# Query projection with both halves of 36 tokens in one stationary operand, in a hybrid decoder step on eight cores

## The chip, the cores and the metric

The kernel runs on one Trainium2 chip, the same program on all 8 cores, each with its own 36 query tokens (32 of the prompt, 4 of one decoding sequence). The metric is the device time of the slowest core in microseconds (us).

## What is computed

One layer of a decoder with a differential attention group and a convolution group. Every core needs, for its tokens, the columns q, k, v and u of one input projection, then attention over 272 prompt keys or 2,052 paged keys, a convolution, an output projection and an MLP:

```
z = rms_norm(x, attn_norm[l]) @ w_in[l]
q = z[..., :D_ATTN].reshape(b, L, 2 * N_HEADS, HEAD_DIM)
...
u = z[..., 3 * D_ATTN:]
return rms_norm(q, q_norm[l]), rms_norm(k, k_norm[l]), v, u
```

Everything is float32. TensorE works in fp32r, so each factor is split in a high part (rounded) and a low part (the rest), and a product is taken as hi·hi + lo·hi + hi·lo.

## The kernel before

**Weights as a stream.** All weights of the layer, 184 chunks of 128x2048 (1,024 KB), pass through a ring of 7 buffers, `raw`, in one fixed order: 8 chunks of W_q, 16 of W_u (the convolution group), 8 of W_k, 8 of W_v, 16 of W_out, 128 of the MLP. SyncE issues the transfer of chunk i when `w_used` says that TensorE is done with chunk i - 7. ScalarE rounds each chunk to `w_hi` (function `hi`, L817), which has 3 buffers, so the cast of chunk i waits until chunk i - 3 is used. VectorE writes the rest in place as `w_lo` (function `lo`, L1054). TensorE then multiplies. ScalarE and VectorE work two chunks ahead of TensorE. All orders are written by hand.

**Activations.** `x_raw` comes in four transfers. ScalarE scales and rounds its 16 tiles (`round_x`, L827), VectorE takes the rest of each (`rest_x`, L1059): tile kt of `a` holds high and low part of 276 tokens, the core's own 36 first, then 30 tokens before them that the convolution needs, then the remaining ones. GpSimd squares `x_raw` meanwhile (L285 to L293). VectorE's order at the start is 4 `rest_x`, `lo(0)`, 4 `rest_x`, `lo(1)`, 8 `rest_x`, and then one `lo` per chunk.

**Narrow stage** (`narrow`, chunks 0 to 23, L358 to L360). The tokens are the stationary operand (66 columns: 36 own and 30 before), the weights move past, 512 columns at a time, and 16 tiles of the contraction are summed in one bank of `acc`. Three matmuls per tile: hi tokens with `w_hi`, lo tokens with `w_hi`, hi tokens with `w_lo`; 4 tiles are in a chunk, so 12 matmuls per chunk. Four chunks make a block of 512 output columns. Chunks 0 to 7 are the two blocks of q (of the 66 rows only 36 are used), chunks 8 to 23 the four blocks of u. Behind each block ScalarE copies the sums to `z_row` (`copy_rows`, L878), TensorE turns them with four transposes (`turn_narrow`, L370; it stands behind the first chunk of the next block), and VectorE scales them into q or u (`take_narrow`, L1067). Behind chunk 3 TensorE also sums the squares of x over the partitions, from which ScalarE makes `rstd` (L821, L823) between its casts of chunks 6 and 7.

**Wide stage** (`wide`, chunks 24 to 39): weights stationary, 276 tokens moving, 48 matmuls per chunk, with the paged keys turned and scored in between. Then the output projection (chunks 40 to 55) and the MLP, which already use a stationary operand with high and low part of 36 tokens side by side (72 columns, `o_op`, `x2_op`, `h_op`) and add the two halves of the result with a matmul against `eyes`, stacked unit matrices (`turn_up`, L745).

Of the kernel before, what the change touches and what calls it, by code (L numbers as in the profile page):

```python
# [21 lines left out]
F32 = mybir.dt.float32  # L22
# [6 lines left out]
P = 128  # L29
# [4 lines left out]
N_META, SEQ, N_SEQ, DEC = 16, 256, 8, 4  # L34
T_P = N_META + SEQ
D = 2048
KT = D // P
N_H, HD = 8, 64
D_ATTN = D_CONV = 1024
TAPS = 31  # L40
PRE = TAPS - 1
D_FF = 8192
N_PAGES, PAGE = 16, 128
# [5 lines left out]
NO = OWN + DEC  # L49
NU = NO + PRE  # L50
T = T_P + DEC
# [4 lines left out]
BLK = 512  # L56
KC = CW // BLK
Q_B, U_B, K_B, V_B = 2, 4, 2, 2
# [15 lines left out]
RAW, HI, AHEAD = 7, 3, 2  # L74
# [9 lines left out]
N_CST = 0  # L84
for _name, _n in (("g_attn", KT), ("g_mlp", KT), ("dw_b", 8), ("ln_g", 8), ("ln_b", 8), ("g_sub", 1), ("g_q", 1),
                  ("g_k", 1), ("lam_q", 2), ("lam_k", 2), ("lane", 1), ("pos", 32), ("neg", 32), ("valid", PRE),
                  ("head_ones", P), ("eye", P), ("ones", P), ("eps", 1),
                  ("taps", 8 * TAPS), ("state", 8 * PRE), ("causal", T), ("new_mask", DEC), ("eyes", NO),
                  ("eye_two", 2 * NO)):
    _C[_name] = slice(N_CST, N_CST + _n)  # L90
    N_CST += _n
# [4 lines left out]
def build_step(nc, x_t, x_own, w_all, cst_in, pages_in, cache_k, cache_v, k_out, v_out, ext_out, y_out):  # L96
    ctx = ExitStack()
    with ctx:
        def sb(name, shape, dt=F32):
            return ctx.enter_context(nc.sbuf_tensor(name, shape, dt))  # L100

        def aliased(*layouts):

            made = []
            for group in layouts[:-1]:
                with ExitStack() as part:
                    made.append([part.enter_context(nc.sbuf_tensor(*g)) for g in group])
            made.append([sb(*g) for g in layouts[-1]])
            return made

        def sem(name):
            return ctx.enter_context(nc.semaphore(name))
# [3 lines left out]
        c = {name: cst[:, s] for name, s in _C.items()}  # L116
        (raw,), (w_lo,) = aliased([("raw", [P, RAW, CW], F32)], [("w_lo", [P, RAW, CW], F32R)])
        w_hi = sb("w_hi", [P, HI, CW], F32R)
# [19 lines left out]
            [("u", [P, 16, NU], F32), ("u_tanh", [P, 8, NU], F32), ("prod", [P, 2, OWN, TAPS], F32)],  # L138
            [("v_t", [P, 4, T], F32), ("v_nat", [P, 3, D_ATTN], F32)])

        (z_row,), (att_t,) = aliased([("z_row", [NU, 2, BLK], F32)], [("att_t", [P, N_PAGES, 4, 16], F32)])
        rstd = sb("rstd", [P, T])
        tmp = sb("tmp", [P, 4, T])
        q = sb("q", [P, N_H, NO])
# [7 lines left out]
        o_op = sb("o_op", [P, KT, 2, NO], F32R)  # L152
# [26 lines left out]
        acc = ctx.enter_context(nc.psum_tensor("acc", [P, 4, 512], F32))  # L179
        aux = ctx.enter_context(nc.psum_tensor("aux", [P, 4, 512], F32))  # L180
# [7 lines left out]
        last_in = [sem(f"last_in{nb}") for nb in range(4)]  # L188
        own_in = sem("own_in")
        hi_ok, lo_ok, w_used = sem("hi_ok"), sem("lo_ok"), sem("w_used")  # L190
        a_hi_ok, a_ok, x_sq_ok, x_sum = sem("a_hi_ok"), sem("a_ok"), sem("x_sq_ok"), sem("x_sum")
        rstd_ok = sem("rstd_ok")
        zeroed = sem("zeroed")
# [2 lines left out]
        z_copied, z_turned, qu_ok = sem("z_copied"), sem("z_turned"), sem("qu_ok")  # L196
# [38 lines left out]
        taps = c["taps"].rearrange("p (a t) -> p a t", t=TAPS)  # L235
# [106 lines left out]
        def _(pe):  # L342
            mm, transpose = nc.tensor.matmul, nc.tensor.transpose
            eye = c["eye"]

            def narrow(i, part):

                b = i // 4
                kt = KC * (i % 4) + part
                if part == 0:  # L350
                    pe.wait_ge(lo_ok, i + 1)
                    if b == 0:
                        pe.wait_ge(a_ok, kt + KC)
                    if i % 4 == 0 and b >= 4:
                        pe.wait_ge(z_copied, b - 3)
                cols = slice(BLK * part, BLK * (part + 1))
                out, hi, lo = acc[0:NU, b % 4, :], w_hi[:, i % HI, cols], w_lo[:, i % RAW, cols]
                mm(out, a[:, kt, 0, 0:NU], hi, start=kt == 0, stop=False)  # L358
                mm(out, a[:, kt, 1, 0:NU], hi, start=False, stop=False)  # L359
                last = mm(out, a[:, kt, 0, 0:NU], lo, start=False, stop=kt == KT - 1)  # L360
                if part == KC - 1:
                    last.then_inc(w_used, 1)

            def turn_narrow(b):

                pe.wait_ge(z_copied, b + 1)
                if b >= 2:
                    pe.wait_ge(qu_ok, b - 1)
                for m in range(4):
                    last = transpose(aux[:, b % 2, NU * m:NU * (m + 1)], z_row[:, b % 2, P * m:P * (m + 1)],  # L370
                                     eye[0:NU, 0:NU])
                last.then_inc(z_turned, 1)

            def wide(i, part):
# [21 lines left out]
            for i in range(K0):  # L396
# [9 lines left out]
                if i == 11:  # L406
# [3 lines left out]
                       start=True, stop=True).then_inc(q_sum, 1)  # L410
# [51 lines left out]
            for s in range(PIECES):  # L462
                i = K0 + s
# [109 lines left out]
            for s in range(4 * V_B):  # L573
                i = V0 + s
# [199 lines left out]
            for kind, b, j in MLP:  # L774
                i = CHUNK_OF[kind, b, j]
# [24 lines left out]
        def _(act):  # L800
            fn, copy = nc.scalar.activation, nc.scalar.copy
# [72 lines left out]
            def copy_rows(b):  # L874
                act.wait_ge(w_used, 4 * (b + 1))
                if b >= 2:
                    act.wait_ge(z_turned, b - 1)
                copy(z_row[:, b % 2, :], acc[0:NU, b % 4, :]).then_inc(z_copied, 1)  # L878

            act.wait_ge(cst_ok, 16)  # L880
            hi(0)
# [21 lines left out]
            for s in range(PIECES):  # L903
                i = K0 + s
# [20 lines left out]
            for s in range(4 * V_B):  # L925
                i = V0 + s
# [70 lines left out]
            for nb in range(4):  # L997
                act.wait_ge(x2_ok, nb + 1)
                cols = slice(BLK * nb, BLK * (nb + 1))
# [42 lines left out]
        def _(dve):  # L1042
            v = nc.vector

            def lo(i):
                if FINE <= i <= LAST:
                    for nb in range(4):
                        cols = slice(BLK * nb, BLK * (nb + 1))
                        dve.wait_ge(hi_ok, FINE + 4 * (i - FINE) + nb + 1)
                        v.tensor_tensor(w_lo[:, i % RAW, cols], raw[:, i % RAW, cols], w_hi[:, i % HI, cols].bitcast(F32),  # L1050
                                        ALU.subtract).then_inc(lo_ok, 1)
                elif i < FINE:
                    dve.wait_ge(hi_ok, i + 1)
                    v.tensor_tensor(w_lo[:, i % RAW, :], raw[:, i % RAW, :], w_hi[:, i % HI, :].bitcast(F32),  # L1054
                                    ALU.subtract).then_inc(lo_ok, 1)

            def rest_x(kt):
                dve.wait_ge(a_hi_ok, kt + 1)
                v.scalar_tensor_tensor(a[:, kt, 1, :], x_raw[:, kt, :], c["g_attn"][:, kt:kt + 1],  # L1059
                                       a[:, kt, 0, :].bitcast(F32), ALU.mult, ALU.subtract).then_inc(a_ok, 1)  # L1060

            def take_narrow(b):

                n, out = (NO, q[:, 4 * b:4 * (b + 1), :]) if b < Q_B else (NU, u[:, 4 * (b - Q_B):4 * (b - Q_B + 1), :])
                dve.wait_ge(z_turned, b + 1)
                dve.wait_ge(rstd_ok, 2)
                v.tensor_tensor(out, aux[:, b % 2, 0:4 * NU].rearrange("p (m t) -> p m t", t=NU)[:, :, 0:n],  # L1067
                                rstd[:, 0:n].unsqueeze(1).to_broadcast([P, 4, n]), ALU.mult).then_inc(qu_ok, 1)

            def take_wide(b, out):  # L1070
# [30 lines left out]
            dve.wait_ge(rows_ok, 2)  # L1101
            v.tensor_copy(rows[:, :], rows_f[:, :]).then_inc(rows_ok, 1)
            v.tensor_tensor(lam_p[:, :], c["lam_q"], c["lam_k"], ALU.mult).then_inc(lam_v, 1)
            for kt in range(KC):
                rest_x(kt)
            lo(0)
            for kt in range(KC, 2 * KC):
                rest_x(kt)
            lo(1)
            for kt in range(2 * KC, KT):  # L1110
                rest_x(kt)


            for i in range(K0):
# [10 lines left out]
                if i == 13:  # L1125
# [4 lines left out]
                    for hg in range(2):  # L1130
                        for half in range(2):
                            part = slice(HD * half, HD * (half + 1))
# [29 lines left out]
            for s in range(PIECES):  # L1162
                i = K0 + s
# [58 lines left out]
            for s in range(4 * V_B):  # L1222
                i = V0 + s
# [205 lines left out]
def build_program(n_phys):  # L1429
    nc = bass.Bass("TRN2", target_bir_lowering=False)  # L1430

    def dram(name, shape, kind, dt=F32):
        return nc.dram_tensor(name, shape, dt, kind=kind).ap()

    i, o = "ExternalInput", "ExternalOutput"
    build_step(nc, dram("x_t", [P, KT, T], i), dram("x_own", [NO, D], i), dram("w_all", [N_CHUNKS, P, CW], i),
               dram("constants", [P, N_CST], i), dram("page_numbers", [P, PIECES], i, I32),
               dram("cache_k", [n_phys, PAGE, D_ATTN], i), dram("cache_v", [n_phys, PAGE, D_ATTN], i),
               dram("k_out", [P, N_H, NU], o), dram("v_out", [P, N_H, NU], o),
               dram("ext_out", [P, 8, 2 * PRE + NO], o), dram("y_out", [NO, D], o))  # L1440
    return nc
# [63 lines left out]
```

## Time and profile before

| | us |
|---|---|
| median of 3 runs | 712.26 (712.25 to 713.28) |
| profiled execution | span 713.3, that run's time 713.28 |
| busy in it: PE, DVE, ACT, POOL | 556.8, 509.5, 427.4, 64.6 |
| spans of the 8 cores | 704.2 to 713.3 |

The span runs from the first to the last instruction of the slowest core, here core 7, and nearly equals the time of that run. PE is TensorE, PEld its weight loads, DVE VectorE, ACT ScalarE, POOL GpSimd, SP SyncE. A matmul's busy time counts until its result is written, so matmuls that follow each other overlap in the records; the distance between two starts is what one costs.

### The profile page before, as it was taken

To read this page: it belongs to the slowest core of one execution; us is meant where nothing else is said; L and a number is where in the kernel's file an instruction comes from. 1 tells how busy PE (TensorE), PEld (TensorE's weight loads), DVE (VectorE), ACT (ScalarE), POOL (GpSimd) and SP (SyncE) were. 2 spreads that over 40 slices of the span, in tenths; PEclk is the share of its full clock that TensorE was granted. 3 is DMA by queue.
4 is the path that set the end of the run, shared out by engine and by line. 5 is a ranking of instruction groups with operands and counts; after the bars stand their busy time and mean duration, and the time that the engine had idled before them with its cause. 6 is when DMAs were issued, how large, how long until landed. Compare 5 with 4: busy or idle time off the path is not lost.

```text
span 713.3 us, 9081 instructions; the slowest of 8 cores (704.2 to 713.3 us)
## 1 busy us (share of the span) xinstructions
PE 556.8 (78%) x3140; PEld 356.5 (50%) x3140; DVE 509.5 (71%) x405; ACT 427.4 (60%) x376; POOL 64.6 (9%) x52
## 2 busy tenths in 40 slices
PE   0389999999999879777758766766766677767988
PEld 0155559989898755434424433433433343334443
DVE  1988884756565247878777778677777777777786
ACT  2556764363553329677666566566665666667676
POOL 3800022642011110000000000000000000000000
PEclk9999999999999989999999999999999999999999
DMA  8869999967596879999999999999999999999992
GB/s 259 299 215 330 338 340 336 316 213 226 168 195 207 283 217 265 339 325 332 334 341 344 334 342 343 339 340 341 339 341 335 335 341 338 335 339 340 331 332 94
DMA packets 30684, 215.11 MB, mean 302 GB/s; under 512 B 3544, under 2 KB 3544, under 8 KB 5096
## 3 DMA queue, kind: packets, MB, share of 16 engines
q1 hardware_dynamic: 27840, 195.78, 82.0%
q0 software_dynamic: 2800, 18.76, 9.2%
q8 instruction: 26, 0.43, 0.2%
q14 instruction: 18, 0.15, 0.1%
HBM read 213.00 MB, written 1.23 MB: 300 GB/s over the span
## 4 chain that ended last, share of the span: by engine, by line
PE 43%; DMA 38%; DVE 8%; ACT 7%; issue 3%; SPq 1%; ACTq 0%; DVEq 0%; POOLq 0%
DMA raw<-w_all 33%; DVE w_lo L1054 7%; ACT w_hi L817 6%; PE acc L388 4%; PE aux L736 4%; PE acc L389 4%; PE acc L390 4%; PE aux L737 4%; PE acc L359 3%; PE acc L358 3%; PE acc L360 3%; DMA page<-cache_v,rows 3%; DMA x_raw<-x_t 2%; PE aux L423 2%; PE acc L631 2%
## 5 line engine op out<-in xcount | busy, mean ns | idle before, releaser
L1054 DVE TENSOR_TENSOR w_lo<-raw,w_hi 128x2048 fp32r<-128x2048 f32 x176 | 405.0, 2305 | 127.7 <-ACT w_hi L817 126.3
L817 ACT CAST w_hi<-raw 128x2048 fp32r<-128x2048 f32 x176 | 335.1, 1907 | 194.4 <-DMA raw<-w_all 119.0
L736 PE MATMUL aux<-w_hi,x_op 128*72 128x512 f32 x256 | 103.5, 404 | 48.7 <-DVE w_lo L1054 48.5
L755 PE MATMUL acc<-w_hi,h_op 128*72 128x512 f32 x208 | 59.8, 410 | 54.6 <-DVE w_lo L1054 54.5
L737 PE MATMUL aux<-w_lo,x_op 128*72 128x512 f32 x256 | 101.4, 396 | 0.0
L388 PE MATMUL acc<-a,w_hi 128*128 128x276 f32 x256 | 80.6, 315 | 1.1 <-ACT z_row L878 0.9
L736 PEld LDWEIGHTS aux<-w_hi,x_op 128*72 128x72 f32 x256 | 36.3, 142 | 88.7 <-issue 71.0
L389 PE MATMUL acc<-a,w_hi 128*128 128x276 f32 x256 | 74.8, 292 | 0.0
L390 PE MATMUL acc<-a,w_lo 128*128 128x276 f32 x256 | 74.7, 292 | 0.0
L755 PEld LDWEIGHTS acc<-w_hi,h_op 128*72 128x72 f32 x208 | 26.1, 145 | 87.9 <-issue 78.7
L358 PE MATMUL acc<-w_hi,a 128*66 128x512 f32 x96 | 39.7, 414 | 32.4 <-DVE w_lo L1054 32.4
L755 PE MATMUL acc<-w_lo,h_op 128*72 128x512 f32 x208 | 58.2, 402 | 0.0
L388 PEld LDWEIGHTS acc<-a,w_hi 128*128 128x128 f32 x256 | 48.8, 191 | 8.6 <-issue 8.1
L389 PEld LDWEIGHTS acc<-a,w_hi 128*128 128x128 f32 x256 | 48.9, 191 | 0.3
L390 PEld LDWEIGHTS acc<-a,w_lo 128*128 128x128 f32 x256 | 49.0, 191 | 0.0
L737 PEld LDWEIGHTS aux<-w_lo,x_op 128*72 128x72 f32 x256 | 36.5, 143 | 17.5 <-issue 0.4
L755 PEld LDWEIGHTS acc<-w_lo,h_op 128*72 128x72 f32 x208 | 30.2, 145 | 19.5 <-issue 1.5
L359 PE MATMUL acc<-w_hi,a 128*66 128x512 f32 x96 | 39.5, 412 | 0.0
L360 PE MATMUL acc<-w_lo,a 128*66 128x512 f32 x96 | 39.4, 410 | 0.0
L358 PEld LDWEIGHTS acc<-w_hi,a 128*66 128x66 f32 x96 | 13.6, 142 | 42.9 <-issue 35.1
L1089 DVE COPY key_t<-aux 128x512 f32<-128x512 f32 x16 | 11.0, 688 | 27.2 <-PE aux L423 27.2
L631 PE MATMUL acc<-w_hi,o_op 128*72 128x512 f32 x64 | 19.8, 434 | 6.7 <-DVE w_lo L1054 6.7
(191 smaller groups left out, 550.3 us busy)
## 6 DMA issues: line engine op xcount, KB each, us to landing
raw<-w_all SPq DMA_DIRECT2D x183, 1024.0 KB, 14.9
x_raw<-x_t SPq DMA_DIRECT2D x4, 552.0 KB, 13.6
raw<-w_all SPq DMA_DIRECT2D x4, 256.0 KB, 12.1
cst<-constants POOLq DMA_DIRECT2D x1, 438.0 KB
ext_out<-ext POOLq DMA_DIRECT2D x1, 384.0 KB, 9.9
x<-x_own POOLq DMA_DIRECT2D x1, 288.0 KB, 7.6
sums_c<-x POOLq DMA_DIRECT2D x1, 288.0 KB, 9.0
y_out<-x SPq DMA_DIRECT2D x4, 72.0 KB
```

The lines of the kernel that those rows point to most:

```text
L358: mm(out, a[:, kt, 0, 0:NU], hi, start=kt == 0, stop=False)
L359: mm(out, a[:, kt, 1, 0:NU], hi, start=False, stop=False)
L360: last = mm(out, a[:, kt, 0, 0:NU], lo, start=False, stop=kt == KT - 1)
L388: mm(out, hi, a[:, kt, 0, :], start=kt == 0, stop=False)
L389: mm(out, hi, a[:, kt, 1, :], start=False, stop=False)
L390: end = mm(out, lo, a[:, kt, 0, :], start=False, stop=kt == KT - 1)
L631: last = mm(acc[0:2 * NO, nb, :], o_op[:, kt].rearrange("p s t -> p (s t)"), w[:, BLK * nb:BLK * (nb + 1)], start=i == O0 and first, stop= ...
L736: mm(aux[0:2 * NO, b % 2, :], op, w_hi[:, i % HI, cols], start=kt == 0, stop=False)
L737: last = mm(aux[0:2 * NO, b % 2, :], op, w_lo[:, i % RAW, cols], start=False, stop=kt == KT - 1)
L755: last = mm(acc[0:2 * NO, nb, :], h_op[:, b % 2, j].rearrange("p s t -> p (s t)"), w[:, BLK * nb:BLK * (nb + 1)], start=b + j == 0 and fir ...
L817: copy(w_hi[:, i % HI, :], raw[:, i % RAW, :]).then_inc(hi_ok, 1)
L1054: v.tensor_tensor(w_lo[:, i % RAW, :], raw[:, i % RAW, :], w_hi[:, i % HI, :].bitcast(F32), ALU.subtract).then_inc(lo_ok, 1)
```

## The change

For the two blocks of q, VectorE copies the own 36 tokens' high and low parts from `a` to `o_op` (a tile that is otherwise written much later), side by side, 4 tiles in one copy, four copies in all. `narrow` then takes 72 columns as the stationary operand: one matmul with `w_hi`, one with `w_lo`, and so 8 matmuls per chunk instead of 12. The result has 72 rows; `turn_narrow` turns and adds them with four matmuls against `eyes` where four transposes stood. `eyes` moves from the late part of the constants to the early one. The product lo·lo is now also summed. The u blocks are as before.

```diff
-                  ("head_ones", P), ("eye", P), ("ones", P), ("eps", 1),
-                  ("taps", 8 * TAPS), ("state", 8 * PRE), ("causal", T), ("new_mask", DEC), ("eyes", NO),
+                  ("head_ones", P), ("eye", P), ("ones", P), ("eps", 1), ("eyes", NO),
+                  ("taps", 8 * TAPS), ("state", 8 * PRE), ("causal", T), ("new_mask", DEC),
...
             def narrow(i, part):
                     if b == 0:
-                        pe.wait_ge(a_ok, kt + KC)
+                        pe.wait_ge(own_ok, i + 1)
...
+                if b < Q_B:
+                    both, out = o_op[:, kt].rearrange("p s t -> p (s t)"), acc[0:2 * NO, b % 4, :]
+                    mm(out, both, w_hi[:, i % HI, cols], start=kt == 0, stop=False)
+                    last = mm(out, both, w_lo[:, i % RAW, cols], start=False, stop=kt == KT - 1)
+                    if part == KC - 1:
+                        last.then_inc(w_used, 1)
+                    return
...
             def turn_narrow(b):
+                    if b < Q_B:
+                        last = mm(aux[:, b % 2, NO * m:NO * (m + 1)], z_row[0:2 * NO, b % 2, cols],
+                                  c["eyes"][0:2 * NO], start=True, stop=True)
...
             def copy_rows(b):
-                copy(z_row[:, b % 2, :], acc[0:NU, b % 4, :]).then_inc(z_copied, 1)
+                n = 2 * NO if b < Q_B else NU
+                copy(z_row[0:n, b % 2, :], acc[0:n, b % 4, :]).then_inc(z_copied, 1)
...
+            def gather_own(i):
+
+                kts = slice(KC * i, KC * (i + 1))
+                dve.wait_ge(a_ok, KC * (i + 1))
+                v.tensor_copy(o_op[:, kts], a[:, kts, :, 0:NO]).then_inc(own_ok, 1)
+
             for kt in range(KC):
                 rest_x(kt)
+            gather_own(0)
             lo(0)
             for kt in range(KC, 2 * KC):
                 rest_x(kt)
+            gather_own(1)
             lo(1)
             for kt in range(2 * KC, KT):
                 rest_x(kt)
+                if kt % KC == KC - 1:
+                    gather_own(kt // KC)
```

VectorE at the start of the program, before: `a` is written by `rest_x`, `w_lo` by `lo`.

```order
L1059 SCALAR_TENSOR_TENSOR a<-x_raw,cst,a 128x276 x4
L1054 TENSOR_TENSOR w_lo<-raw,w_hi 128x2048
L1059 SCALAR_TENSOR_TENSOR a<-x_raw,cst,a 128x276 x4
L1054 TENSOR_TENSOR w_lo<-raw,w_hi 128x2048
L1059 SCALAR_TENSOR_TENSOR a<-x_raw,cst,a 128x276 x8
L1054 TENSOR_TENSOR w_lo<-raw,w_hi 128x2048 x5
```

The same place now (its lines are 13 higher):

```order
L1072 SCALAR_TENSOR_TENSOR a<-x_raw,cst,a 128x276 x4
L1121 COPY o_op<-a 128x288
L1067 TENSOR_TENSOR w_lo<-raw,w_hi 128x2048
L1072 SCALAR_TENSOR_TENSOR a<-x_raw,cst,a 128x276 x4
L1121 COPY o_op<-a 128x288
L1067 TENSOR_TENSOR w_lo<-raw,w_hi 128x2048
L1072 SCALAR_TENSOR_TENSOR a<-x_raw,cst,a 128x276 x4
L1121 COPY o_op<-a 128x288
L1072 SCALAR_TENSOR_TENSOR a<-x_raw,cst,a 128x276 x4
L1121 COPY o_op<-a 128x288
L1067 TENSOR_TENSOR w_lo<-raw,w_hi 128x2048 x5
```

One copy stands ahead of `lo(0)`, two ahead of `lo(1)`, and all four ahead of `lo(2)`.

TensorE at the end of chunk 4, where the first block is turned, before:

```order
L358 MATMUL acc<-w_hi,a 66x512
L359 MATMUL acc<-w_hi,a 66x512
L360 MATMUL acc<-w_lo,a 66x512
L370 MATMUL aux<-cst,z_row 128x66 x4
L358 MATMUL acc<-w_hi,a 66x512
```

The same place now:

```order
L360 MATMUL acc<-w_hi,o_op 72x512
L361 MATMUL acc<-w_lo,o_op 72x512
L380 MATMUL aux<-cst,z_row 128x36 x4
L360 MATMUL acc<-w_hi,o_op 72x512
L361 MATMUL acc<-w_lo,o_op 72x512
```

Two matmuls per tile instead of three, and the four that turn stand at the same place, with 36 moving columns in place of 66.

## Rows read from the trace of the kernel before

**Rows 1.** Spans of the cores with the mean granted TensorE clock: the slowest.

```profile
core 7: 713.3 us, clock 0.981
```

**Rows 2.** Windows of core 7: busy time (instructions) per engine, PEclk, DMA share, GB/s.

```profile
core 7: us, PE busy (x) PEld busy (x) DVE busy (x) ACT busy (x) POOL busy (x), PEclk, DMA share, GB/s
...
34.20:36.73 2.53, 0.11 (x1) 0.03 (x1) 2.53 (x3) 1.90 (x1) 0.00 (x0) 1.00 0.54 87
36.73:41.27 4.54, 4.54 (x12) 2.20 (x12) 4.54 (x9) 0.00 (x0) 0.00 (x0) 0.62 0.47 191
42.27:59.88 17.61, 17.61 (x81) 10.69 (x82) 14.35 (x10) 11.94 (x10) 0.00 (x0) 1.00 0.90 277
59.88:107.23 47.35, 46.36 (x211) 27.10 (x210) 39.98 (x26) 34.30 (x24) 3.95 (x3) 1.00 1.00 339
107.23:220.00 112.77, 112.01 (x1077) 103.86 (x1078) 69.80 (x88) 54.69 (x75) 30.74 (x23) 1.00 0.79 243
```

**Rows 3.** Timeline of TensorE: start, duration, line, shapes [idle before <-releaser].

```profile
36.73 0.42 PE L358 MATMUL acc<-w_hi,a 128*66 128x512 f32 x1 [2.43 <-DVE w_lo L1054]
...
37.72 0.63 PE L359 MATMUL acc<-w_hi,a 128*66 128x512 f32 x1
...
40.70 0.57 PE L360 MATMUL acc<-w_lo,a 128*66 128x512 f32 x1
42.27 0.42 PE L358 MATMUL acc<-w_hi,a 128*66 128x512 f32 x1 [1.00 <-DVE w_lo L1054]
...
59.19 0.39 PE L358 MATMUL acc<-w_hi,a 128*66 128x512 f32 x1
...
59.88 0.39 PE L358 MATMUL acc<-w_hi,a 128*66 128x512 f32 x1
...
107.23 0.36 PE L388 MATMUL acc<-a,w_hi 128*128 128x276 f32 x1 [0.87 <-ACT z_row L878]
```

**Rows 4.** Timeline of VectorE, 34 to 47 us.

```profile
34.20 2.28 DVE L1054 TENSOR_TENSOR w_lo<-raw,w_hi 128x2048 fp32r<-128x2048 f32 x1
36.40 3.42 DVE L1059 SCALAR_TENSOR_TENSOR a<-x_raw,cst,a 128x276 fp32r<-128x276 f32 x8
39.73 6.69 DVE L1054 TENSOR_TENSOR w_lo<-raw,w_hi 128x2048 fp32r<-128x2048 f32 x3
```

**Rows 5.** Timeline of ScalarE: casts of chunks 5, 6, 7 and 26, and what stands between.

```profile
45.34 1.92 ACT L817 CAST w_hi<-raw 128x2048 fp32r<-128x2048 f32 x1 [2.07 <-PE acc L360]
48.09 1.91 ACT L817 CAST w_hi<-raw 128x2048 fp32r<-128x2048 f32 x1 [0.84 <-PE acc L360]
...
50.96 0.44 ACT L823 ACTIVATE rstd<-rstd 128x276 f32<-128x276 f32 x1
51.57 1.91 ACT L817 CAST w_hi<-raw 128x2048 fp32r<-128x2048 f32 x1 [0.17 <-PE acc L360]
53.38 0.16 ACT L895 ACTIVATE lam_e<-aux 128x2 f32<-128x2 f32 x1
...
107.78 1.92 ACT L817 CAST w_hi<-raw 128x2048 fp32r<-128x2048 f32 x1 [0.69 <-DMA raw<-w_all]
```

**Rows 6.** Timeline of TensorE: four transposes, and `turn_up`'s four matmuls (eight records).

```profile
51.31 0.41 PE L370 MATMUL aux<-cst,z_row 66*128 66x66 f32 x4
51.53 0.43 PE L358 MATMUL acc<-w_hi,a 128*66 128x512 f32 x1
...
328.11 0.98 PE L745 MATMUL aux<-cst,up_c 72*128 72x36 f32 x8
329.08 0.42 PE L736 MATMUL aux<-w_hi,x_op 128*72 128x512 f32 x1
```

**Rows 7.** Timeline of VectorE: an own-result wait, and one input of 128x288.

```profile
78.99 0.51 DVE L1127 SCALAR_TENSOR_TENSOR q<-q,cst,q_sq 128x288 f32<-128x288 f32 x1
79.67 0.37 DVE L1134 COPY q_blk<-q 64x16 f32<-64x16 f32 x2 [0.17 <-DVE q L1127]
...
253.56 0.31 DVE L1285 TENSOR_SCALAR o_op<-conv_s 128x288 fp32r<-128x288 f32 x1
```

More of the change, by code:

```diff
@@ L139, in build_step @@
             [("v_t", [P, 4, T], F32), ("v_nat", [P, 3, D_ATTN], F32)])
-        (z_row,), (att_t,) = aliased([("z_row", [NU, 2, BLK], F32)], [("att_t", [P, N_PAGES, 4, 16], F32)])
+        (z_row,), (att_t,) = aliased([("z_row", [2 * NO, 2, BLK], F32)], [("att_t", [P, N_PAGES, 4, 16], F32)])
         rstd = sb("rstd", [P, T])
@@ L190, in build_step @@
         hi_ok, lo_ok, w_used = sem("hi_ok"), sem("lo_ok"), sem("w_used")
+        own_ok = sem("own_ok")
         a_hi_ok, a_ok, x_sq_ok, x_sum = sem("a_hi_ok"), sem("a_ok"), sem("x_sq_ok"), sem("x_sum")
@@ L369, in turn_narrow @@
                 for m in range(4):
-                    last = transpose(aux[:, b % 2, NU * m:NU * (m + 1)], z_row[:, b % 2, P * m:P * (m + 1)],
-                                     eye[0:NU, 0:NU])
+                    cols = slice(P * m, P * (m + 1))
+                    if b < Q_B:
+                        last = mm(aux[:, b % 2, NO * m:NO * (m + 1)], z_row[0:2 * NO, b % 2, cols],
+                                  c["eyes"][0:2 * NO], start=True, stop=True)
+                    else:
+                        last = transpose(aux[:, b % 2, NU * m:NU * (m + 1)], z_row[0:NU, b % 2, cols], eye[0:NU, 0:NU])
                 last.then_inc(z_turned, 1)
@@ L1066, in take_narrow @@
                 dve.wait_ge(rstd_ok, 2)
-                v.tensor_tensor(out, aux[:, b % 2, 0:4 * NU].rearrange("p (m t) -> p m t", t=NU)[:, :, 0:n],
+                v.tensor_tensor(out, aux[:, b % 2, 0:4 * n].rearrange("p (m t) -> p m t", t=n),
                                 rstd[:, 0:n].unsqueeze(1).to_broadcast([P, 4, n]), ALU.mult).then_inc(qu_ok, 1)
```

## The prediction

> **What bounds the kernel now.** I read first which core is slowest [rows 1]: core 7, whose 713.3 us are all but the 713.28 us of that run, 1.0 us above the median of 712.26. Then the busy time in windows [rows 2], because the change touches only chunks 0 to 7 and the question is what their stage hands on. From 42.27 us TensorE has no pause: 17.61 of 17.61 us busy in the rest of the q stage, 46.36 of 47.35 in the u stage, 112.01 of 112.77 in the wide stage up to 220 us. So whatever TensorE gains or loses by the start of the wide stage at 107.23 us [rows 3] goes through to the stages behind, whose transfers are released by TensorE's progress too. I count it one to one.
>
> The second reading is what else is nearly full. In the u stage DMA runs at share 1.00 and 339 GB/s [rows 2]: a chunk of 1.049 MB takes 3.1 us, while TensorE uses one every 2.96 us (47.35 / 16). The ring makes up the rest, and at its end ScalarE's cast of chunk 26 waits 0.69 us for its transfer [rows 5]. There is little room for TensorE to be early.
>
> The third is what releases TensorE at the start. Chunks 1 and 2 both begin when VectorE's `w_lo` is done, behind idle times of 2.43 and 1.00 us [rows 3]. TensorE is not the bound there, VectorE is: it works without a pause from 34.20 us (`lo(1)`, eight `rest_x`, then three `lo` in 6.69 us) [rows 4]. A `lo` every 2.20 us (6.69 less the last one's 2.29, halved) is the fastest pace at which chunks can come.
>
> **The four copies** (added). An operation of one input, 128x288 to fp32r, takes 0.31 us; a VectorE instruction that waits for the one ahead starts 0.17 us behind its end, where one that doesn't starts some 0.08 us before it (eight `rest_x` end at 39.82, the next operation starts at 39.73) [rows 4, 7]. Each copy thus costs 0.17 + 0.31 = 0.48 us. Bounds: 0.31 if the wait overlaps, and 0.56 if it runs at one element per cycle as the 0.51 us of a 128x288 operation with two inputs would suggest. All four stand ahead of `lo(2)`: it ends at 39.73 + 2.29 + 4 x 0.48 = 43.94 instead of 42.02, and chunk 2 starts 0.25 us later, at 44.19 instead of 42.27. Chunks 0 and 1 start 0.5 and 1.0 us later; that matters only for the transfers of chunks 7 and 8, which their shorter work releases about 1 us earlier: no loss, and the gain stays in the ring.
>
> **Eight matmuls instead of twelve** (removed: 32 in 8 chunks). One costs 0.23 us at the full clock, (59.88 - 59.19) / 3, and 0.425 us at half, (40.70 - 37.72) / 7 [rows 3]. A chunk goes from 2.77 to 1.85 us, or from 5.1 to 3.4. At full clock that is 32 x 0.23 = 7.4 us of TensorE's work, but the pace is then VectorE's 2.20 us.
>
> **The clock.** After the idle 2.43 us, with TensorE busy for 0.11 of 2.53 us [rows 2], the granted clock fell in the middle of chunk 1, to 0.62 in the mean over 36.73 to 41.27 us: 1.2 instead of 2.4 GHz for some 3.4 us, then back. Now chunk 1 has a third less work and the gap to chunk 2 grows from 1.00 us to over 3 (chunk 1 runs from 37.7 to about 40.5, chunk 2 starts at 44.19). I expect a fall of the same length at chunk 2, so that it costs 3.3 us instead of 1.85.
>
> The rule behind this is in the Trainium skill, TensorE: Matmul & The Clock Gate, Part 1: the halved clock is the default state and activity lifts it, so less work in a stretch can make the rest of it slower. By that rule the fall comes and chunks 0 to 7 end even with before; by an undisturbed 2.4 GHz they would end 1.3 us sooner. The trace of before agrees as far as it goes, with the 0.62.
>
> **The schedule up to chunk 8.** Chunk 2: 44.19 to 47.5. Chunk 3, with `w_lo` long ready, at full clock: to 49.4. Its signal (0.2 us later) lets ScalarE cast chunk 6, at 49.6. From there to the start of chunk 7's cast lie a cast, `copy_rows` and the two steps of `rstd`: 48.09 to 51.57 before, 0.17 of it waiting [rows 5], so 3.3 us: 52.9. Cast 1.9, `lam_e`, cast of chunk 8 at 55.0, done at 56.9. VectorE's `lo(7)` runs 54.9 to 57.1 and `lo(8)` until 59.4, so chunk 8 starts at 59.65. Before: 59.88 [rows 3]. The q stage ends 0.2 us sooner: 1.9 us went to copies, 1.4 to the clock, and VectorE and ScalarE set the rest.
>
> **The turning** (changed). Four transposes held TensorE 0.22 us (51.31 to 51.53), `turn_up`'s four matmuls of exactly the new shape 0.97 us (328.11 to 329.08) [rows 6]: 0.75 us more each. The first stands behind chunk 4, where TensorE waits for VectorE anyway; if that cover were gone it would cost the 0.75 too. The second stands behind chunk 8, in the full u stage: +0.75 us.
>
> **At nothing**: `copy_rows` and `take_narrow` keep their columns; 72 columns for 66 in the weight load, in the shadow of the matmuls; 18 KB more in the first constants transfer, under 0.1 us.
>
> **Sum**: -0.2 + 0.75 = +0.5 us by the start of the wide stage, so 713.8 for the profiled execution and 712.8 for the median. A measurement of this kernel tells about 0.2%, 1.4 us, from nothing: my forecast is **no change**.
>
> **Rivals.**
> *No fall of the clock.* If what chunk 1 does before its idle time keeps 2.4 GHz, as before in chunk 2 (PEclk 1.00 from 42.27 us behind 1.00 us of idling), chunk 3 ends at 48.2, everything behind is 1.3 us sooner, the sum is -0.7: 711.5. Against it: the longer idle time. Still within 0.2%.
> *Slower: the half clock stays through chunk 3.* Before, the clock was back only behind eight matmuls at 0.425 us [rows 3], as many as the whole of chunk 2 now has, and where the fall begins inside a chunk differs. Where it stays for chunk 3, that takes 3.4 us instead of 1.85, its signal is 1.5 us later, and from there every step hangs on it: +2.0 us, 714.3. The point from which it decides is chunk 3's end: later than 50.3 us, the kernel is over 0.2% slower.
> *TensorE's saving comes through.* If the copies are short and partly hidden in the waits of the start (0.31 us each, two of them free: 1.3 us less) and the clock stays up, the sum is -2.0; the 7.4 us of saved work cannot come, since a TensorE 2 to 3 us earlier meets chunks whose transfers are not there [rows 5]. 710.2.
> *It doesn't carry over.* What is won or lost by 107 us could vanish in the stages behind. Those are full on TensorE, so I give it no time of its own: it is the same as no change.
>
> **How the numbers follow.** Forecast 0.45 (with the last rival), no fall 0.22, half clock through chunk 3 0.20, saving through 0.13. The time is the likeliest, 712.8. The range runs from the third rival to just past the second with the copies at 0.56 us: 710.4 to 714.6. Over 0.2% faster: nearly all of the saving case and a little of the no-fall case, 0.16. Over 0.2% slower: most of the half-clock case and a little of the forecast's tail, 0.22. Within: 0.62.
>
> **What would show it.** In the profile after: four copies near 0.3 us with 0.17 us of idle ahead; chunk 2 at about 44.2 us; matmuls 0.43 us apart in it and 0.23 from chunk 3 on; a cast of chunk 7 near 52.9; chunk 8 at 59.7; the turning 0.97 us; the wide stage at 107.7 instead of 107.23. It is wrong if the wide stage starts more than 1.4 us away from before, or if the end moves by something that this start doesn't show.

## The result, and the profile after

| | before, same chip | after |
|---|---|---|
| median (us) | 711.7, 13 runs | 713.9, 13 runs (712.34 to 716.43) |
| ratio | | 1.0036, 95% interval 1.0025 to 1.0047 |
| profiled execution | | time 714.13, longest span 712.6 (core 3) |

The change makes the kernel 0.36% **slower**, about 2.6 us, and the interval lies wholly above the 0.2% from which the prediction counts a difference. In every run of the kernel after, the time is some 1.5 us above its longest span (714.13 and 712.6, 713.62 and 712.1). So the execution that the prediction took as the 713.28 us run, with a span of 713.3, was most likely another one; the terms of its sum are differences and don't depend on it.

The slowest core is now core 3; before it was core 7. I compare core 3 with core 3, and then means over the cores. Windows of core 3, before:

```profile
core 3: us, PE busy (x) PEld busy (x) DVE busy (x) ACT busy (x) POOL busy (x), PEclk, DMA share, GB/s
28.00:44.00 16.00, 11.55 (x31) 5.82 (x30) 16.00 (x15) 4.01 (x3) 5.43 (x4) 0.79 0.57 188
44.00:60.00 16.00, 16.00 (x75) 9.75 (x74) 12.77 (x10) 10.94 (x9) 0.00 (x0) 1.00 0.94 297
60.00:107.00 47.00, 46.20 (x210) 26.94 (x208) 39.62 (x26) 34.22 (x24) 3.96 (x3) 1.00 0.99 338
```

and after:

```profile
28.00:44.00 16.00, 7.13 (x17) 3.66 (x18) 15.48 (x20) 3.80 (x2) 4.89 (x3) 0.98 0.63 207
44.00:60.00 16.00, 15.28 (x64) 9.13 (x64) 14.16 (x10) 11.78 (x10) 0.00 (x0) 0.91 0.84 250
60.00:107.00 47.00, 45.77 (x212) 27.28 (x210) 38.20 (x25) 32.57 (x23) 4.60 (x2) 1.00 0.99 337
```

Read the last column first. From 28 to 44 us the stream is 19 GB/s faster (0.30 MB more), from 44 to 60 us it is 47 GB/s slower (0.75 MB less). That leaves it 0.45 MB behind, 1.3 us at 337 GB/s, and from 60 us on it runs at share 0.99 as before. At that share there is nothing left to make up the gap with. TensorE's busy time from 60 to 107 us falls from 46.20 to 45.77 us.

VectorE after, core 3, for [rows 4]:

```profile
26.38 2.44 DVE L1121 CAST o_op<-a 128x288 fp32r<-128x288 f32 x1
28.74 2.28 DVE L1067 TENSOR_TENSOR w_lo<-raw,w_hi 128x2048 fp32r<-128x2048 f32 x1
...
36.84 1.75 DVE L1072 SCALAR_TENSOR_TENSOR a<-x_raw,cst,a 128x276 fp32r<-128x276 f32 x4
38.69 0.31 DVE L1121 CAST o_op<-a 128x288 fp32r<-128x288 f32 x1
38.91 1.75 DVE L1072 SCALAR_TENSOR_TENSOR a<-x_raw,cst,a 128x276 fp32r<-128x276 f32 x4
40.77 0.31 DVE L1121 CAST o_op<-a 128x288 fp32r<-128x288 f32 x1
41.29 6.70 DVE L1067 TENSOR_TENSOR w_lo<-raw,w_hi 128x2048 fp32r<-128x2048 f32 x3 [0.21 <-issue]
```

From 36.84 to 41.29 are 4.45 us where eight `rest_x` took 3.33 [rows 4]: 0.56 us per copy in the mean, 0.40 for the third and 0.71 for the fourth, 0.31 of each busy. The first copy took 2.44 us. TensorE after, for [rows 3, 6]:

```profile
37.17 0.67 PE L360 MATMUL acc<-w_hi,o_op 128*72 128x512 f32 x1 [2.24 <-DVE w_lo L1067]
...
43.83 0.67 PE L360 MATMUL acc<-w_hi,o_op 128*72 128x512 f32 x1 [3.35 <-DVE w_lo L1067]
44.30 0.63 PE L361 MATMUL acc<-w_lo,o_op 128*72 128x512 f32 x1
...
46.44 0.55 PE L360 MATMUL acc<-w_hi,o_op 128*72 128x512 f32 x1
46.83 0.39 PE L361 MATMUL acc<-w_lo,o_op 128*72 128x512 f32 x1
47.05 0.39 PE L360 MATMUL acc<-w_hi,o_op 128*72 128x512 f32 x1
...
51.67 1.05 PE L380 MATMUL aux<-cst,z_row 72*128 72x36 f32 x8
52.56 0.43 PE L360 MATMUL acc<-w_hi,o_op 128*72 128x512 f32 x1
```

Chunk 2 starts at 43.83 behind 3.35 us of idling and runs at half the clock (1.2 GHz): the matmuls are 0.43 us apart, and on this core 0.23 from chunk 3 on. Six of the eight cores had the half clock in a part of chunk 3 too; core 0, after:

```profile
46.46 0.63 PE L360 MATMUL acc<-w_hi,o_op 128*72 128x512 f32 x1
46.88 0.63 PE L361 MATMUL acc<-w_lo,o_op 128*72 128x512 f32 x1
...
48.16 0.59 PE L360 MATMUL acc<-w_hi,o_op 128*72 128x512 f32 x1
48.59 0.40 PE L361 MATMUL acc<-w_lo,o_op 128*72 128x512 f32 x1
48.83 0.40 PE L360 MATMUL acc<-w_hi,o_op 128*72 128x512 f32 x1
```

Its chunk 3 starts at 46.46 us; the first five follow each other at 0.43 us, the rest at 0.23 to 0.24. On core 3 the turning holds TensorE 0.89 us.

Then the transfers. The issue of chunk 9 on SyncE's queue waits for the end of chunk 2. Core 3, before:

```profile
45.30 3.08 SPq L252 DMA_DIRECT2D raw<-w_all  x2
```

and after:

```profile
47.29 2.17 SPq L253 DMA_DIRECT2D raw<-w_all  x2
```

What ScalarE and TensorE wait for between 60 and 125 us, core 3, before (us in total, times, longest):

```profile
ACT w_hi L817 <- DMA raw<-w_all: 5.8, 2, 4.2
```

and after:

```profile
ACT w_hi L829 <- DMA raw<-w_all: 14.1, 9, 3.4
...
PE aux L383 <- ACT z_row L891: 1.2, 1, 1.2
...
PE aux L435 <- ACT key_t L845: 0.4, 1, 0.4
```

Casts waited for transfers twice before, nine times now, and two waits of TensorE are new: ScalarE works in order, so a cast that stands waiting for its transfer holds the copy behind it, which needs no transfer. ScalarE after, core 3:

```profile
95.96 1.91 ACT L829 CAST w_hi<-raw 128x2048 fp32r<-128x2048 f32 x1 [1.71 <-DMA raw<-w_all]
97.77 0.58 ACT L891 COPY z_row<-acc 66x512 f32<-66x512 f32 x1
...
116.53 1.90 ACT L829 CAST w_hi<-raw 128x2048 fp32r<-128x2048 f32 x1 [3.12 <-DMA raw<-w_all]
118.34 0.58 ACT L845 COPY key_t<-aux 128x512 f32<-128x512 f32 x1
```

The table has means over cores, from each core's own timeline, in us; the columns are the starts of chunks, the issue of chunk 9's transfer, the last packet of chunk 24's, and the time from chunk 25 to chunk 26, between which the first keys are turned. The runs came from four chips (P to S), which differ by up to 10 us in the kernel before, so rows are compared within a chip. Means leave out cores whose granted clock was below 1.00 between 58 and 125 us; on chip R those are all of die 0. Names are those of the next section; e0 is the kernel before and e13 the changed one, run again.

| kernel, chip | chunk 2 | issue 9 | chunk 8 | chunk 9 | landed 24 | wide, 24 | 25 to 26 | chunk 32 |
|---|---|---|---|---|---|---|---|---|
| before, P | 41.3 | 44.4 | 58.9 | 62.0 | 98.0 | 106.3 | 9.4 | 181.7 |
| after, P | 43.4 | 46.7 | 59.2 | 62.8 | 99.9 | 107.6 | 10.2 | 183.7 |
| e1, Q | 43.1 | 46.6 | 61.1 | 64.2 | 100.9 | 108.8 | 10.6 | 185.3 |
| e2, Q | 41.4 | 44.4 | 57.0 | 60.6 | 98.9 | 106.4 | 11.0 | 183.3 |
| e6, Q | 43.3 | 45.4 | 57.6 | 61.3 | 99.0 | 106.8 | 10.2 | 182.9 |
| e5, Q | 40.0 | 42.5 | 56.0 | 59.7 | 97.0 | 104.9 | 10.8 | 181.6 |
| e0, R | 40.9 | 43.9 | 58.4 | 61.5 | 97.5 | 105.8 | 10.1 | 181.8 |
| e7, R | 42.7 | 46.4 | 58.9 | 62.5 | 99.5 | 107.3 | 9.3 | 182.6 |
| e11, R | 39.6 | 41.9 | 55.7 | 59.3 | 96.1 | 103.7 | 9.3 | 178.9 |
| e12, R | 39.9 | 43.0 | 58.1 | 61.1 | 96.7 | 105.4 | 9.3 | 180.6 |
| e13, S | 43.8 | 47.3 | 59.6 | 63.2 | 101.9 | 109.9 | 10.4 | 186.4 |
| e15, S | 41.7 | 44.7 | 57.0 | 60.6 | 98.5 | 106.2 | 9.3 | 181.7 |
| e8, S | 43.6 | 47.2 | 59.5 | 64.0 | 101.6 | 109.3 | 10.8 | 186.1 |
| e14, S | 41.2 | 43.3 | 56.2 | 59.8 | 97.8 | 105.5 | 9.4 | 181.0 |

The first two rows tell the loss: 2.3 us in the issue of chunk 9, 1.9 in the landing of chunk 24, 1.3 at the wide stage, 2.0 at chunk 32, and 2.3 where the output projection starts (263.7 instead of 261.4).

### The profile page after: what moved, and what is told of

The parts are those of the page before. It is cut to its first block, busy times and chain, and to the rows that moved or that the text cites. A ratio compares the mean times of both kernels' runs of the same rounds, so it can differ in the third digit from the quotient of the medians.

```text
span 712.6 us, 9041 instructions; the slowest of 8 cores (705.6 to 712.6 us)
## 1 busy us (share of the span) xinstructions
PE 548.8 (77%) x3116; PEld 351.0 (49%) x3116; DVE 510.3 (72%) x409; ACT 426.8 (60%) x376; POOL 68.1 (10%) x52
## 4 chain that ended last, share of the span: by engine, by line
DMA 38%; PE 36%; DVE 10%; ACT 7%; issue 6%; POOL 0%; DVEq 0%; SPq 0%; ACTq 0%; POOLq 0%
DMA raw<-w_all 35%; DVE w_lo L1067 7%; ACT w_hi L829 6%; PE acc L400 4%; PE acc L401 3%; PE acc L402 3%; PE acc L767 3%; DMA page<-cache_v,rows 2%; PE aux L748 2%; PE acc L643 2%; PE aux L749 2%; DVE a L1072 2%; PE aux L435 2%; PE acc L366 2%; PE acc L367 2%
## 5 line engine op out<-in xcount | busy, mean ns | idle before, releaser
L748 PE MATMUL aux<-w_hi,x_op 128*72 128x512 f32 x256 | 103.5, 404 | 47.3 <-DVE w_lo L1067 47.0
L767 PE MATMUL acc<-w_hi,h_op 128*72 128x512 f32 x208 | 58.1, 401 | 54.6 <-DVE w_lo L1067 54.3
L767 PE MATMUL acc<-w_lo,h_op 128*72 128x512 f32 x208 | 56.5, 393 | 0.0
L360 PE MATMUL acc<-w_hi,o_op 128*72 128x512 f32 x32 | 15.6, 487 | 37.2 <-DVE w_lo L1067 37.2
L360 PEld LDWEIGHTS acc<-w_hi,o_op 128*72 128x72 f32 x32 | 5.5, 173 | 42.2 <-issue 40.5
L366 PE MATMUL acc<-w_hi,a 128*66 128x512 f32 x64 | 25.3, 396 | 0.3 <-DVE w_lo L1067 0.3
L643 PE MATMUL acc<-w_hi,o_op 128*72 128x512 f32 x64 | 19.7, 433 | 7.5 <-DVE w_lo L1067 6.0
L367 PE MATMUL acc<-w_hi,a 128*66 128x512 f32 x64 | 25.3, 395 | 0.0
```

What stands on the lines that cost most here:

```text
L360: mm(out, both, w_hi[:, i % HI, cols], start=kt == 0, stop=False)
L643: last = mm(acc[0:2 * NO, nb, :], o_op[:, kt].rearrange("p s t -> p (s t)"), w[:, BLK * nb:BLK * (nb + 1)], start=i == O0 and first, stop= ...
L748: mm(aux[0:2 * NO, b % 2, :], op, w_hi[:, i % HI, cols], start=kt == 0, stop=False)
L767: last = mm(acc[0:2 * NO, nb, :], h_op[:, b % 2, j].rearrange("p s t -> p (s t)"), w[:, BLK * nb:BLK * (nb + 1)], start=b + j == 0 and fir ...
```

## The experiments

### The copies alone (e1)

The kernel before with the four copies in their places; its matmuls don't read them.

```diff
+            def gather_own(i):
+                kts = slice(KC * i, KC * (i + 1))
+                dve.wait_ge(a_ok, KC * (i + 1))
+                v.tensor_copy(o_op[:, kts], a[:, kts, :, 0:NO]).then_inc(own_ok, 1)
...
+            gather_own(0)
...
+            gather_own(1)
...
+                if kt % KC == KC - 1:
+                    gather_own(kt // KC)
```

> The kernel before with only the four copies added on VectorE; three matmuls per tile and four transposes as before. Theory A (the copies delay the third w_lo, so the transfers from chunk 9 on are released late, and the weight stream is then full and never makes it up): chunk 2 starts 1.9 us later, TensorE is busy from there, the wide stage starts 1.9 us later, and the time is 2 to 3 us above before (ratio 1.003 to 1.004). Theory B (the loss comes from the half clock and the dearer turning, the copies are covered): ratio 1.000 to 1.001.

Measured: 724.32 against 721.77, ratio 1.0031 (1.0007 to 1.0054). The copies by themselves cost about what the whole change costs (on another chip), so within these intervals the 32 matmuls that the change saves give nothing back. Its chunk 2 (43.1) and its issue of chunk 9 (46.6) are as late as those of the change. The reason is the clock: on five of its eight cores all 12 matmuls of chunk 2 are 0.23 us apart, and from the start of chunk 2 to that issue e1 needs 3.5 us, the change with its eight matmuls mostly at half clock 3.4.

### The copies on ScalarE (e2)

The change with `gather_own` moved to ScalarE, behind its casts of chunks 0 to 2.

```diff
+                if i < 3:
+                    gather_own(i)
+                if i == 2:
+                    gather_own(3)
...
-            gather_own(0)
...
-            gather_own(1)
...
-                if kt % KC == KC - 1:
-                    gather_own(kt // KC)
```

> The change with the four copies on ScalarE, which idles there, instead of VectorE. Theory A: chunk 2 starts at the time of before (about 42 us on the core that was slowest), eight matmuls at half clock end it about when twelve at full clock did, the transfer of chunk 9 is issued as before, and the time is within 0.7 us of before (ratio 0.999 to 1.001). Theory B: the clock still falls and the turning is still dear, so most of the loss stays (ratio 1.002 to 1.004).

Measured: 723.26 against 721.77, ratio 1.0020 (1.0001 to 1.0040), more than theory A allows. Chunk 9 starts at 60.6, 2 us ahead of the changed kernel on chips P and S, but the wide stage not before 106.4: the lead of TensorE is spent waiting for transfers, since chunk 9's was issued at 44.4, no sooner than before on chip P. And the wait for keys is longest here. ScalarE of core 5 shows the cast that holds them:

```profile
117.08 1.90 ACT L829 CAST w_hi<-raw 128x2048 fp32r<-128x2048 f32 x1 [4.11 <-DMA raw<-w_all]
118.89 0.58 ACT L845 COPY key_t<-aux 128x512 f32<-128x512 f32 x1
```

and TensorE of core 5 what it costs:

```profile
119.72 1.07 PE L435 MATMUL aux<-cst,page 128*128 128x128 f32 x8 [1.71 <-ACT key_t L845]
```

There is no profile of the kernel before from chip Q, so how the 0.2% that are left divide between these waits and the clock is not shown. The clock did still fall: TensorE idles only 1.88 to 2.07 us ahead of chunk 2 here, and yet on six of the eight cores some or all of chunk 2's matmuls are 0.43 us apart.

### Filling the gap (e6)

The change with 14 matmuls of 276 columns between chunks 1 and 2 on TensorE, into a part of `aux` that nothing reads. They are added work without a use.

```diff
+                if i == 2:
+                    for _ in range(14):
+                        mm(aux[0:2 * NO, 3, 0:T], o_op[:, 0].rearrange("p s t -> p (s t)"), a[:, 0, 0, :],
+                           start=True, stop=True)
```

> The change with 14 more matmuls of 276 columns into an unused PSUM bank between chunk 1 and chunk 2, so that TensorE doesn't idle there. If the half clock in chunk 2 is a cost: chunk 2 takes 1.85 us instead of 3.4, the cast of chunk 6 starts some 1.2 us earlier than in the change, and the time is 1 us below the change's (ratio to before 1.001 to 1.003). If the clock costs nothing, because VectorE and the transfers set the pace anyway: the time of the change, 1.0036.

Measured: 722.96 against 721.77, ratio 1.0014 (0.9996 to 1.0031). TensorE of core 7:

```profile
40.37 1.93 PE L411 MATMUL aux<-a,o_op 128*72 128x276 f32 x14
43.77 0.42 PE L360 MATMUL acc<-w_hi,o_op 128*72 128x512 f32 x1 [1.47 <-DVE w_lo L1071]
44.02 0.40 PE L361 MATMUL acc<-w_lo,o_op 128*72 128x512 f32 x1
```

Chunk 2 starts as late as in the change, but the matmuls of chunks 2 and 3 are 0.23 to 0.26 us apart on all eight cores. So chunk 3 ends at 47.5 us in the mean instead of 49.1, and chunk 9 is issued at 45.4. Against the change on chip P the half clock is thus worth 1.3 us at that issue; against its starts on chips R and S (e7, e13) it is 1.0 and 1.9. Of the 2.3 us lost there, 1.3 are then the clock, and the other 1.0 are the copies' 2.0 less the 1.0 that eight matmuls instead of twelve give back at full clock. At the landing and the wide stage e6 is 0.9 and 0.8 us ahead of the change on chip P, but the change itself differs there by 2.0 and 2.3 us between chips (after and e13), so what the clock is worth further on is not shown.

### `lo(2)` ahead of the last four `rest_x` (e5)

e2, and VectorE does `lo(2)` before tiles 12 to 15 of `rest_x`, which chunk 3 alone needs.

```diff
-            for kt in range(2 * KC, KT):
+            for kt in range(2 * KC, 3 * KC):
+                rest_x(kt)
+            lo(2)
+            for kt in range(3 * KC, KT):
                 rest_x(kt)
...
-                lo(i + AHEAD)
+                if i:
+                    lo(i + AHEAD)
```

> The change with the copies on ScalarE, and VectorE's w_lo of chunk 2 ahead of its last four rest_x instead of behind them. Theory A: chunk 2 starts 1.7 us sooner, about 40.4 us on the core that was slowest, transfers from chunk 9 on are released that much sooner, and the time is 1.5 to 2.5 us below before (ratio 0.9965 to 0.998). If the start isn't what the stream hangs on, ratio 0.999 to 1.001.

Measured: 720.5 against 721.77, ratio 0.9987 (0.9963 to 1.0011), short of the 0.998 expected. Against e2, with this one edit between them, chunk 9 is issued 1.9 us earlier, and chunk 24 lands 1.9 us earlier, the wide stage starts 1.5 us and chunk 32 1.7 us earlier. One us at the issue of chunk 9 is nearly one us at 180 us.

### Noise, and the keys ahead of the cast (e0, e7)

> The kernel before, unchanged, for a profile of it from the chip of these runs. Both theories: ratio 1.000 within 0.2%. If the transfers of this chip are slower than those of the first profile, this shows in the landing of chunk 27, and the distance between the starts of chunks 25 and 26 on TensorE, 9.4 us in the mean of the cores in the first profile, is longer here too.

Measured: the kernel before against itself, 716.63 and 717.2, ratio 0.9993 (0.9962 to 1.0024). On this chip an interval is 0.3% wide to either side.

e7 is the change, with ScalarE's first `copy_keys` ahead of the cast of chunk 27.

```diff
+                if s == 1:
+                    copy_keys(0)
...
-                if s:
+                if s > 1:
```

> The change, with ScalarE's first copy of turned keys ahead of its cast of chunk 27 instead of behind it. Theory A, second part (the later weight stream holds ScalarE at that cast, and TensorE waits for the keys behind it): the 0.8 us that chunk 25's stretch grew by go away (25 to 26 back to 9.4 us), and the time is about 1 us below the change's (ratio to before 1.001 to 1.003). If that wait is not on the path, the ratio stays 1.0036 and the start of chunk 32 on TensorE doesn't move.

Measured: 714.96 against 717.2, ratio 0.9983 (0.9960 to 1.0006). ScalarE of core 7:

```profile
116.14 0.59 ACT L845 COPY key_t<-aux 128x512 f32<-128x512 f32 x1 [4.63 <-PE aux L435]
116.62 1.91 ACT L829 CAST w_hi<-raw 128x2048 fp32r<-128x2048 f32 x1
```

The wait of TensorE for the keys is gone: 9.3 us from chunk 25 to 26 on every core, against 10.1 in the kernel before on this chip, which loses there too. The wide stage still starts 1.5 us behind e0's, and 0.8 us are left at chunk 32. The median, below the 1.001 to 1.003 expected, says a gain beyond that; the interval doesn't exclude a tie, and where more would come from after chunk 32 stays open.

### All three together, and without the two matmuls (e11, e12)

e11 is the change with the edits of e2, e5 and e7. e12 is the kernel before (three matmuls, no copies) with those of e5 and e7. Their difference is the value of the two matmuls where nothing stands in their way.

> The change with the copies on ScalarE, w_lo of chunk 2 ahead of the last four rest_x, and the first keys copied ahead of the cast of chunk 27. Theory A: the wide stage starts 1 us before that of before, nothing is lost in chunk 25, chunk 32 starts about 1 us earlier; ratio 0.997 to 0.9995. If the parts don't add up, ratio 1.000.

Measured: 712.46 against 717.2, ratio **0.9942** (0.9920 to 0.9964). It is faster than the kernel before, by more than the 0.997 expected. Waits of its core 7 between 60 and 125 us, where the change has 14.1 us for transfers on core 3:

```profile
ACT w_hi L829 <- PE acc L368: 11.6, 13, 1.7
```

ScalarE's casts wait for TensorE again, and what is left for transfers on that core is 3.0 us, twice.

> The kernel before (three matmuls, no copies) with the same two moves: w_lo of chunk 2 ahead of the last four rest_x, and the first keys ahead of the cast of chunk 27. Theory A: the gain is in the moves, not in the two matmuls, since the transfers set the pace by the end of the narrow stage: ratio 0.997 to 0.9995, as the same moves on the change give. If the two matmuls are worth something once the copies are off VectorE, this one is 1 us or more behind that one.

Measured: median 716.99 (715.28 to 731.28, 8 runs), without a ratio. In the table's means, of four cores in one profile each, e12 starts chunk 32 at 180.6, e11 at 178.9 and e0 at 181.8. So the two orders are worth 1.2 us by then, and two matmuls instead of three another 1.7. e12's median doesn't show its 1.2 us; its runs spread too widely to say.

### The copies on ScalarE, keys first, no change in VectorE's order (e15), and the change again (e13)

> The change, unmodified, beside the next three on one chip. Both theories: ratio 1.002 to 1.005. It is the base for the others: stretch of chunk 25 on undisturbed cores 10.2 us, cast of chunk 27 behind its transfer.

Measured on a third chip: 724.82 against 721.96, ratio 1.0041 (1.0021 to 1.0061). The loss repeats.

> The change with the copies on ScalarE and the first keys copied ahead of the cast of chunk 27; VectorE's order as in the change. Theory A: the copies' 1.9 us and the keys' 0.8 us are the whole loss, so the time is at or a little below before: ratio 0.997 to 1.000. If there is a loss of another kind in the two-matmul form (clock, turning), ratio above 1.001.

Measured: 721.19, ratio 0.9995 (0.9974 to 1.0017). Against e13, chunk 9 is issued 2.6 us earlier and the wide stage starts 3.7 us earlier. With the copies off VectorE and the keys out of the cast's shadow, the change is a draw; the reordered `lo(2)` is what e11 has beyond it.

### The second turning twice (e8)

```diff
-                        last = mm(aux[:, b % 2, NO * m:NO * (m + 1)], z_row[0:2 * NO, b % 2, cols],
-                                  c["eyes"][0:2 * NO], start=True, stop=True)
+                        for _ in range(b + 1):
+                            last = mm(aux[:, b % 2, NO * m:NO * (m + 1)], z_row[0:2 * NO, b % 2, cols],
+                                      c["eyes"][0:2 * NO], start=True, stop=True)
```

> The change with the four turning matmuls of the second q block done twice. If TensorE sets the pace behind chunk 8, chunk 9 starts 0.9 us later than in the change and so does chunk 23; if the transfers set it by then, chunk 9 starts 0.9 us later and chunk 23 and the wide stage hardly move, so that the dearer turning costs nothing at the end.

Measured: 725.21 against 721.96, ratio 1.0020 (0.9994 to 1.0046). Chunk 9 starts 0.8 us later than in e13, as it must, but the wide stage 0.6 us sooner, in one profile of each. 0.8 us more work for TensorE at the start of the u stage did not show at its end, as when the transfers set the pace.

### The best version, filled (e14)

e11 with 8 filling matmuls.

> All that helped together: copies on ScalarE, w_lo of chunk 2 ahead of the last four rest_x, first keys ahead of the cast of chunk 27, and 8 filling matmuls between chunks 1 and 2 that keep TensorE busy. Without the filling this was at 0.9942 of before. If the half clock still costs something there, 0.992 to 0.994; if the transfers set the pace already, 0.994 to 0.996.

Measured: 720.34 against 721.96, ratio 0.9971 (0.9948 to 0.9993). Expected to be the best, at 0.992 to 0.996, it wasn't: its chunk 2 starts at 41.2, 1.6 us later than in e11 on another chip. In e11 TensorE idled only 0.21 to 0.29 us ahead of chunk 2 on the cores of the table, so there was little left to fill, and the filling itself runs to 41.35 on core 7:

```profile
40.17 1.18 PE L411 MATMUL aux<-a,o_op 128*72 128x276 f32 x8
```

## Why the prediction was right in its range and wrong in its mechanism

The likeliest forecast, no change, missed: the kernel lost 2.6 us where the sum had 0.5. The measured 713.9 lies in the range, on the side that had a chance of 0.22, and partly by luck: the sum starts from the 712.26 of the first three runs, and 13 runs of the kernel before have 711.7. (The lower end of the range, 710.4, lies above the 710.2 of the rival that it was to start from; nothing hangs on it here.) By its steps:

**What bounds the start: right.** VectorE releases chunks 1 and 2 in both kernels, and e1 shows that the time is lost there.

**The four copies: right in size.** 0.56 us each in the mean instead of 0.48, and chunk 2 2.0 us later instead of 1.9. The upper bound, also 0.56, stood for a slower copy, and its working from the 0.51 us does not come out; what came was a copy of 0.31 us as forecast, with more idle time around it. The first copy's 2.44 us fell into a stretch with room for it (the four `rest_x` behind it took 3.37 us on core 3, 7.43 before): chunk 1 starts 1.0 us later, as forecast.

**The clock: half right.** The fall in chunk 2 came, with 0.43 us between matmuls. "0.23 from chunk 3 on" held on cores 1 and 3 alone; on the other six the half clock went on for three to five matmuls of chunk 3. From the start of chunk 2 to the end of chunk 3 the mean is 5.75 us, as before with half as many matmuls again, where the forecast had 5.2 (44.19 to 49.4); e6, at full clock, needed 4.2. The slower rival, half clock through chunk 3, thus came in part, but not to its point: chunk 3 ended at 49.1 us in the mean and at 49.9 on the latest core, before 50.3. That its 714.3 us is near the measured time is luck, since most of the loss came in another way.

**Chunk 8: off by 0.5 us.** 0.3 later in the mean instead of 0.2 sooner. This is the same 0.5 us: the end of chunk 3 came 2.0 us later than before, where 49.4 is 1.4 later than core 7's 48.0, and the cast of chunk 7 came at 52.4 instead of 50.7 in the mean, 1.7 later where the forecast had 1.3.

**The ring: this step failed.** "No loss, and the gain stays in the ring" was said of chunks 7 and 8, whose transfers are released by chunks 0 and 1. Chunk 8 was issued 0.6 us sooner, where about 1 was forecast. But the same delay that the sum carried for chunk 2, 1.9 us and half a clock, also holds the release of chunk 9's transfer, and of those behind it, and that was left out: the issue came 2.3 us later. The stream runs at share 0.84 from 44 to 60 us, where it had 0.94 on the same core, and then at 0.99 to the wide stage, late by what it lost. The table shows how firm this is: over its 14 rows chunk 24 lands 53.1 to 54.6 us after the issue of chunk 9, whether that is at 41.9 or at 47.3. With TensorE at three matmuls and few transfers late (before, e0, e12), the wide stage starts 8.3 to 8.7 us behind that landing; in all others 7.5 to 8.0, so there the transfer decides.

**The turning's 0.75 us: the size nearly right, its place in the sum wrong.** It holds TensorE 0.89 us instead of 0.22, 0.67 more, and that still shows at the start of chunk 9 (62.8 instead of 62.0). But doubling it moved nothing at the wide stage (e8). It counts only where TensorE sets the pace, and it no longer did. The sum had +0.5 us at the wide stage out of -0.2 and +0.75; measured is +1.3, made of other things.

**One to one to the end: not quite.** +1.3 at chunk 24 became +2.0 at chunk 32 because the late stream also lengthens the wait for keys behind the cast of chunk 27 by 0.8 us (10.2 instead of 9.4). Then it is +2.3 at the output projection. What lies between there and the 2.6 us of the times I did not trace: the mean span of the eight profiled cores moved only from 709.9 to 710.5 us, in one execution of each.

**TensorE's saving** was capped by transfers, as that rival said, yet not lost for good: where the stream is released earlier, it is worth 1.7 us (e11 against e12).

## What to carry to other kernels

With a weight stream that runs at its full rate, cost an edit at the issue of the next transfers and not at TensorE: here a delay in what frees a buffer was a hole in the stream, and nothing behind it gave it back. When removing work from an engine that waits, first look at which engine it waits for, and put the price of the removal, here four copies, somewhere else. Gaps that a removal leaves ahead of short work can also cost it the full clock, as in chunks 2 and 3 here. And look at what stands behind a cast that may wait for its transfer: that wait is inherited by copies that need no transfer at all.

## What the runs showed of the hardware

The first copy took 2.44 us where the others took 0.31. GpSimd of core 3, after, at that time:

```profile
26.11 2.54 POOL L291 TENSOR_TENSOR x_sq<-x_sq,x_sq_next 128x1104 f32<-128x1104 f32 x1
28.79 4.38 POOL L294 TENSOR_TENSOR x_sq<-x_sq 128x552 f32<-128x552 f32 x2
```

The copy starts at 26.38, when GpSimd's operation is under way, and ends at 28.82, 0.17 us behind GpSimd's end at 28.65. That is 2.1 us more than the same copy alone. Over the cores it is the same: the first copy takes 1.95 to 2.44 us on all eight cores of after, and 0.31 on core 1 of e1 and core 0 of e13, where no GpSimd operation was under way. The Trainium skill, SBUF — State Buffer, section SBUF: two separate sides, says that a VectorE operation in one of its two-port modes, or with two inputs in SBUF, and a GpSimd operation take their common port pair as an exclusive lock for a whole instruction, and the one that comes second blocks; this trace agrees, with the 2.44 us. Which mode the copy ran in, no run shows.

On chip R, TensorE of die 0 got neither of its two clock levels in the u stage. The kernel before (e0), 84 to 113 us, core 0:

```profile
84.00:113.00 29.00, 28.13 (x118) 16.91 (x117) 21.99 (x12) 18.63 (x13) 3.20 (x3) 0.83 1.00 334
```

and core 7:

```profile
84.00:113.00 29.00, 28.02 (x152) 18.93 (x151) 21.75 (x12) 17.03 (x12) 3.95 (x3) 1.00 1.00 335
```

Both are busy 28 of 29 us and move 334 and 335 GB/s, but the granted clock is 0.83 in the mean on one and 1.00 (2.4 GHz) on the other. The Trainium skill, TensorE: Matmul & The Clock Gate, Part 1, tells of a current limit that takes a whole die to 13/16 (0.81) of the clock; the 0.81 to 0.83 of the four cores of die 0, beside 1.00 on those of die 1, fits it, but no run here tested that cause. That page lets a third busy core on a die suffice for it; here all four cores of die 1, just as busy, kept 1.00, so in this case that was not enough.
